# Two transformer-like blocks on eight cores: two heads' keys made earlier, decay factors kept in PSUM, score-weighted rows in plain fp32, two ring places filled earlier, values ahead of a gate

## The chip, the cores and the metric

The kernel runs on all 8 cores of one Trainium2 chip, the same program on each. Each core makes 64 of the 512 output rows and exchanges nothing with the others: it gets the sequence shifted so that its own rows are the last 64 and all earlier rows stand before them. The metric is the time of one execution on the device in microseconds (us), that of the slowest core. Engines: PE (TensorE, matmuls; PEld is its weight load), DVE (VectorE), ACT (ScalarE), POOL (GpSimd), SP (SyncE, which here only issues DMAs). Each has its own instruction stream, in order; they meet through semaphores.

## The reference, cut to what matters

```python
def first_block(x, mem, ...):                       # not touched by the change
    proj = rmsnorm(x, norm_g) @ w_in
    y_a = mlstm(...) * silu(z_a); y_b = pool(...) * silu(z_b); y_c = attention(...) * silu(z_c)
    return rmsnorm(x + concat([y_a, y_b, y_c]) @ w_out, final_norm_g)         # this is x1

def second_block(h, ...):
    p = h @ w_in_2 + b_in                                                     # 9 parts
    a_u, a_v, q, k, v, r, a_low, g_a, g_b = split(p)
    y_a = gelu(a_u) * (tril(w_s) @ layer_norm(gelu(a_v)) + b_s)               # the mixer
    log_f = log_sigmoid(a_low @ w_gate2 + b_gate) / 16
    o = gla(q, k, v, log_f)                  # decayed causal linear attention, 4 heads
    o = o * rsqrt(mean(o * o, per head) + eps)
    y_b = o * norm_g * silu(r)
    m = sigmoid(g_a) * y_a + sigmoid(g_b) * y_b
    h = layer_norm(ALPHA * h + m @ w_out_2)
    f = square(relu(h @ w_ff1)) @ w_ff2                                       # 1024 -> 4096 -> 1024
    return layer_norm(ALPHA * h + f)
```

All in fp32: x is 512 x 1024, w_in_2 1024 x 7184, w_ff1 and w_ff2 4 M elements each.

## The kernel before, in words

The first block (up to about 340 us) makes x1 for all 512 rows. Its products are three f32r matmuls each (`three`, lines 627 to 631: operands split in a high and a low part; high by high, low by high, high by low). The second block, which the change is about, needs from all 512 rows only the keys and the decays, since a core makes just its last 64 rows (`OWN`). The values are never made for all rows: scores times x1 comes first (`weighted_x1`, result `BT`), then that times the value weights (`gla_values`), plus the sums of the scores times the value bias (`PSUMS`, `V_BIAS`).

**PE's program order** is the plain list at the end of the PE stream (lines 1227 to 1263): queries, a_low, keys of head 0 (second half), gate logits, rows product a_u (`rows_product`: 8 chunks x 2 halves of plain fp32 matmuls, the two halves on the two 64-column halves of the array), mixer values a_v, keys of heads 1, 2, 3, g_a, products with past keys, six levels of products inside the own chunk (`level_products`), r, `weighted_x1`, u's transposes, g_b, `mixer`, `gla_values`, warming matmuls, o's transposes, w_out2, statistics, h1's transposes, four ff1 products and four ff2 products. `keys(h, m)` makes half m (256 rows) of head h's keys: 8 chunks x 3 matmuls.

**The key weights** (`KEY_W`) are split high and low by ACT (`key_weights_hi`, L1538) and DVE. **The levels' decay factors** (`LEVEL_E`) are written by DVE (L2319, L2320), exponentiated by ACT (L1673) and multiplied into keys and queries by DVE (L2331), all in SBUF. **`weighted_x1`** uses `three`: ACT and DVE split x1 (`X1H`, `X1L`) and the scores (`SCORES_H`, `SCORES_L`) for it, which takes the room of ring place 7 (`X1H`).

**The weights** of the second block come as 34 loads (numbered 0 to 33 below; 30 of 2 MB, the last four of 1 MB) in a ring of 11 places, all issued by SP in order (`load_own`, L2522). `place_of` says which place a load goes to; it is issued when the place's last block was used by PE. Two extra gates stand in SP's list: loads 12 to 17 wait for the last keys' matmul (`full(sp, ("k2", H - 1))`), and loads from 18 on for the last of `weighted_x1`. The order of the blocks is k2, q2, a_u, a_v, g_a, r, g_b, v2, w_out2, ff1, ff2.

**Banks.** `take`, `give`, `full`, `free` and `drained` hand a PSUM bank from PE to the engine that empties it and back. POOL makes the reciprocal roots and issues three small DMAs behind `own_scores` (L2496 to L2498: value bias, mixer weights `WST`, `BS`); the mixer on PE waits for `WST` and `BS`, and `gla_values` for the value bias.

Of the kernel before, what the change touches and what calls it, by code (L numbers as in the profile page):

```python
# [23 lines left out]
P = 128  # L24
S = 512
D = 1024
# [4 lines left out]
H = 4  # L31
# [68 lines left out]
def own_list():  # L100
# [13 lines left out]
    for name, c0 in (("a_u", 0), ("a_v", D), ("g_a", low0 + THIN), ("r", 4 * D), ("g_b", low0 + THIN + D), ("v2", 3 * D)):  # L114
        stream(name, "w_in_2", c0, D)
# [8 lines left out]
def two_blocks(nc, a, out, m_spill):  # L124
# [42 lines left out]
    for i in (1, 0):  # L167
# [117 lines left out]
             for h, o in enumerate((56, 64, 40, 48))]  # L285
    X1H = at("x1_hi", [P, TT, D], TURNED + 16 * K1, f32r)
    X1L = at("x1_lo", [P, TT, D], A, f32r)
    SCORES_H = at("scores_t_hi", [P, TT, H * OWN], A + 56 * K1, f32r)
    SCORES_L = at("scores_t_lo", [P, TT, H * OWN], A + 71 * K1, f32r)
# [5 lines left out]
    LEVEL_E = at("level_decay", [P, LEVELS, H, OWN], A + 56 * K1)  # L295
# [5 lines left out]
    PSUMS = at("score_sums", [1, H * OWN], A + 70 * K1)  # L301
# [8 lines left out]
    V_BIAS = at("v_bias_row", [1, 2, GW], A + 66 * K1)  # L310
# [32 lines left out]
    with ctx:  # L343
# [46 lines left out]
        x1_rows_hi, x1_rows_lo, scores_hi, scores_lo = (sem(s) for s in ("x1_rows_hi", "x1_rows_lo", "scores_t_hi", "scores_t_lo"))  # L390
        v_bias_in = sem("v_bias_row_in")
# [5 lines left out]
        v_var, vhat_done, u_gated, o_squared, m_ready = (sem(s) for s in ("sg_v_var", "v_hat", "u_gated", "o_squared", "m_t"))  # L397
        half_var, row_var, h1_ready, h2_done = sem("half_row_mean_var"), sem("row_var"), sem("h1_t"), sem("h2_done")
# [154 lines left out]
        place_of += [(7, 10, 3, 2, 5, 6, 4, 9, 0, 1)[(i - LAST_PLACE) % 10] for i in range(LAST_PLACE, len(streams))]  # L553
# [36 lines left out]
        def when_done(key, ready, k):  # L590

            return (ready, 1) if k < KC - 1 else (bank_free[turn[key][0]], 1)
# [9 lines left out]
        def each_token(c):  # L602

            return VC[:, c:c + KC].unsqueeze(2).to_broadcast([P, KC, OWN])

# [6 lines left out]
        def _(pe):  # L612
# [447 lines left out]
            def when(key, ready, x, k):  # L1060

                if k < KC - 1:
                    pe.wait_ge(ready, k + 1)
                else:
                    drained(pe, key)
                return x[:, k, :]

            def residual(dst, x):

                pe.wait_ge(alpha_set, 1)  # L1070
                for j in range(4):
                    for e in range(2):
                        pe.matmul(dst[half(e), tile_of(j)], x(4 * e + j), ALPHA_I[:, :], start=False, stop=False)
# [45 lines left out]

            def mixer_values():  # L1120
# [27 lines left out]
            def level_products():  # L1148

                pe.wait_ge(level_qk, 2)  # L1150
# [38 lines left out]
            def gla_values():  # L1189
# [5 lines left out]
                for g, k0 in own_blocks["v2"]:  # L1195
# [7 lines left out]
                    if k < KC - 1:  # L1203
                        used(last, g)
                        pe.wait_ge(v_bias_in, 16)
                        for h in order:
                            pe.matmul(dst[h % 2][half(h // 2), 0:DV], PSUMS[0:1, OWN * h:OWN * h + OWN], V_BIAS[0:1, h // 2, DV * (h % 2):DV * (h % 2) + DV],
# [21 lines left out]
            keys(0, 1)  # L1229
            drained(pe, "q2")  # L1230
# [4 lines left out]
            keys(1, 1)  # L1235
# [1473 lines left out]
```

## Time and profile before

| | us |
|---|---|
| median of 3 runs | 556.02 |
| lowest and highest of the 3 | 540.94, 572.42 |
| the profiled execution | 541.26 |
| its span, first to last instruction, slowest core (core 6) | 539.3 |
| spans of cores 0 to 7 | 536.5, 530.0, 528.0, 537.7, 539.1, 529.2, 539.3, 529.3 |
| PE busy, DVE, ACT, POOL | 515.6, 311.4, 227.8, 36.0 |
| second block on core 6, from about 340 us | 200 |

PE is busy 96% of the span, but a busy PE is not one that sets the end: what ends last has to be read from the chain of waits and the DMA's share by stretch. Cores 0, 3, 4 and 6 are near 538 us, cores 1, 2, 5 and 7 near 529.

### The profile page before, as it was taken

The page shows a single profiled execution, that of the slowest core. Times are in us where ns is not written, and L with a number is a line of the kernel's source. Part 1 is how long each engine was busy: PE and PEld are TensorE (multiplying, and loading weights), DVE is VectorE, ACT ScalarE, POOL GpSimd, SP SyncE. Part 2 cuts the span into 40 slices and gives each one's busy share as a digit, 9 for nine tenths or more (in the row PEclk, how much of TensorE's full clock was granted, in tenths as well). Part 3 has the DMA queues.
Part 4 walks back from the last instruction along what each step waited for, and adds up shares of the span by engine and source line. Part 5 has one row for each costly group of instructions (what it writes and reads, how often), then busy time and mean ns, then how long its engine had stood idle before and what let it go on. Part 6 is the DMA issues. An engine that isn't in the chain of part 4 may idle for free.

```text
span 539.1 us, 6830 instructions; the slowest of 8 cores (528.0 to 539.3 us)
## 1 busy us (share of the span) xinstructions
PE 515.6 (96%) x2769; PEld 382.3 (71%) x2769; DVE 311.4 (58%) x443; ACT 227.8 (42%) x301; POOL 36.0 (7%) x62
## 2 busy tenths in 40 slices
PE   6799999999999999999999999999999999999964
PEld 5786888888888888888888887863766945533321
DVE  2469767787877876677899768555248222300002
ACT  3577557547744316735355346455343210011000
POOL 0033101000000010000000102100001002000000
PEclk9999999999999999999999999999999999999998
DMA  7795677570422221320286667999949999999992
GB/s 187 223 336 223 164 285 188 95 218 3 154 80 79 78 79 33 111 94 23 103 273 193 115 225 239 329 349 324 338 136 311 306 318 337 306 362 337 343 382 84
DMA packets 14271, 112.69 MB, mean 209 GB/s; under 512 B 2076, under 2 KB 2908, under 8 KB 5536
## 3 DMA queue, kind: packets, MB, share of 16 engines
q1 hardware_dynamic: 12080, 101.21, 54.4%
q0 software_dynamic: 1792, 10.76, 10.0%
q8 instruction: 22, 0.36, 0.3%
q10 hardware_dynamic: 368, 0.28, 0.2%
q14 instruction: 9, 0.07, 0.1%
HBM read 111.98 MB, written 0.27 MB: 208 GB/s over the span
## 4 chain that ended last, share of the span: by engine, by line
PE 82%; DMA 11%; DVE 3%; SPq 1%; issue 1%; ACT 1%; POOL 0%; POOLq 0%; DVEq 0%
PE bank L629 19%; PE bank L631 19%; PE bank L630 19%; PE bank L1052 12%; DMA own_w<-in_w_own 6%; DMA w_raw_vm<-in_w_blocks 3%; PE bank L1131 3%; PE bank L724 2%; DMA w_raw<-in_w_blocks 2%; PE bank L840 2%; PE bank L1200 1%; SPq L2527 1%; DVE w_lo L1732 1%; PE bank L1087 1%; PE bank L1214 1%
## 5 line engine op out<-in xcount | busy, mean ns | idle before, releaser
L629 PE MATMUL bank<-act_t_hi,w_hi 128*128 128x512 f32 x224 | 88.0, 393 | 0.0
L631 PE MATMUL bank<-act_t_hi,w_lo 128*128 128x512 f32 x224 | 87.3, 390 | 0.0
L630 PE MATMUL bank<-act_t_lo,w_hi 128*128 128x512 f32 x224 | 87.2, 389 | 0.0
L1732 DVE TENSOR_TENSOR w_lo<-w_raw,w_hi 128x2048 fp32r<-128x2048 f32 (+2 forms) x25 | 46.4, 1864 | 34.5 <-ACT w_hi L1290 23.5
L631 PEld LDWEIGHTS bank<-act_t_hi,w_lo 128*128 128x128 f32 x224 | 42.0, 188 | 8.9
L630 PEld LDWEIGHTS bank<-act_t_lo,w_hi 128*128 128x128 f32 x224 | 42.1, 188 | 8.5
L629 PEld LDWEIGHTS bank<-act_t_hi,w_hi 128*128 128x128 f32 x224 | 42.1, 188 | 8.5
L2403 DVE BATCH_NORM_STATS2 bn<-bank 128x6 f32<-128x512 f32 x2 | 1.4, 700 | 70.0 <-PE bank L1052 70.0
L1290 ACT ACTIVATE w_hi<-w_raw 128x2048 fp32r<-128x2048 f32 (+1 forms) x19 | 33.7, 1773 | 8.4 <-PE bank L631 7.0
L1052 PE MATMUL bank<-own_w,hidden_t 128*64 128x512 f32 x128 | 28.7, 596 | 4.9 <-DMA own_w<-in_w_own 4.9
L1052 PE MATMUL bank<-own_w,h_t 128*64 128x512 f32 x128 | 28.1, 594 | 0.5 <-DVE h_t L2419 0.5
L1052 PE MATMUL bank<-own_w,x_t_chunk 128*64 128x512 f32 x128 | 28.3, 595 | 0.0
L629 PE MATMUL bank<-w_hi,y_left_hi 128*128 128x512 f32 x72 | 28.2, 392 | 0.0
L631 PE MATMUL bank<-w_hi,y_left_lo 128*128 128x512 f32 x72 | 28.1, 390 | 0.0
L630 PE MATMUL bank<-w_lo,y_left_hi 128*128 128x512 f32 x72 | 28.0, 389 | 0.0
L1052 PEld LDWEIGHTS bank<-own_w,hidden_t 128*64 128x64 f32 x128 | 8.9, 137 | 23.3 <-issue 17.3
L1884 DVE SCALAR_TENSOR_TENSOR qk<-bank,vector_columns_sb,qk 128x511 f32<-128x511 f32 (+2 forms) x24 | 17.9, 748 | 8.2 <-ACT qk L1480 7.6
L1052 PEld LDWEIGHTS bank<-own_w,h_t 128*64 128x64 f32 x128 | 9.8, 137 | 16.8 <-issue 16.2
L1052 PEld LDWEIGHTS bank<-own_w,x_t_chunk 128*64 128x64 f32 x128 | 8.8, 137 | 17.0 <-issue 17.0
L1712 ACT ACTIVATE relu_rows<-bank 128x512 f32<-128x512 f32 x4 | 2.4, 598 | 42.6 <-PE bank L1052 42.6
L1501 ACT ACTIVATE y_left_hi<-y 128x1024 fp32r<-128x1024 f32 x9 | 9.4, 1053 | 22.1 <-PE bank L631 16.7
L629 PE MATMUL bank<-act_t_hi,k_w_hi 128*128 128x256 f32 x64 | 18.6, 290 | 0.0
(395 smaller groups left out, 1106.4 us busy)
## 6 DMA issues: line engine op xcount, KB each, us to landing
own_w<-in_w_own SPq DMA_DIRECT2D x30, 2048.0 KB, 19.6
w_raw<-in_w_blocks SPq DMA_DIRECT2D x19, 1024.0 KB, 5.8
w_vo_sums<-in_vo_quadrants POOLq DMA_DIRECT2D x4, 1024.0 KB, 7.9
w_out_sums<-in_wo_quadrants POOLq DMA_DIRECT2D x4, 1024.0 KB, 9.2
own_w<-in_w_own SPq DMA_DIRECT2D x4, 1024.0 KB, 35.4
w_vo_sums<-in_vo_quadrants SPq DMA_DIRECT2D x3, 1024.0 KB, 6.0
residual<-in_x SPq DMA_DIRECT2D x4, 512.0 KB, 12.2
w_out_sums<-in_wo_quadrants SPq DMA_DIRECT2D x2, 1024.0 KB, 8.8
```

The costliest lines, as they stand in the source:

```text
L629: pe.matmul(dst, lh, rh, start=start, stop=False, skip_group_check=onto)
L630: pe.matmul(dst, lh, rl, start=False, stop=False, skip_group_check=onto)
L631: return pe.matmul(dst, ll, rh, start=False, stop=stop, skip_group_check=onto)
L724: last = pe.transpose(dst[:, tile_of(i)], src(i), IDENT[:, :])
L840: last = pe.matmul(dst[:, c:c + P + 1], PP[h % 2][:, w:w + P], V[:, i, h, :], start=i == 0, stop=i == j)
L1052: last = pe.matmul(dst[half(e), :], x, w[:, kk, 512 * e:512 * e + 512], start=fresh and k == 0, stop=bool(end) and k == KC - 1)
L1087: last = pe.matmul(dst[0:6 * THIN, :], LOW_W[:, k, :], x[:, k, :], start=k == 0 and x is TH, stop=k == KC - 1 and x is TL)
L1131: last = pe.matmul(dst[i][:, :], X1O[:, k, :], w[:, kk, 512 * i:512 * i + 512], start=False, stop=k == KC - 1)
L1290: act.activation(WH[slot_of(n)][:, c0:w], raw_of(n)[:, c0:w], ACT.Copy).then_inc(w_hi, 1)
L1501: act.activation(wo_left(x)[0][:, :, :], wo_left_of(x), ACT.Copy).then_inc(x_hi, 1)
L1732: return dve.tensor_tensor(dst, src, hi.bitcast(f32), ALU.subtract)
L1884: ins = dve.scalar_tensor_tensor(QK[:, c, back:S], b[:, 0:S - back], col(C_CW + 8 * (3 - back) + c), QK[:, c, back:S], ALU.mult, ALU.add)
```

## The change

Key weights of heads 0 and 1 move to the room of ring place 5 and are split behind x1's second turn; head 1's second half of the keys comes right behind head 0's; place 5 and the places after it are then filled without waiting for the last keys' matmul, so that loads 8 to 12 stand ahead of that gate and 13 to 18 behind it. The levels' decay factors live in three PSUM banks. `weighted_x1` takes x1 and the scores as they are (plain fp32), so the four split tensors are gone and place 7 is free earlier; the scores' sums become four matmuls on 32 columns each, with the value bias on rows 0, 32, 64 and 96 of a zeroed tile (one POOL memset and four DMAs in place of one DMA). Value weights are loaded and multiplied ahead of g_b, the gate by g_b is applied to the normed o by halves, w_out2's residual goes ahead of its product, o's and ln1's transposes go by halves, and one run of warming matmuls (`WARM_O`) and one copy in the statistics leave the chain.

```diff
-    for name, c0 in ((... ("r", 4 * D), ("g_b", low0 + THIN + D), ("v2", 3 * D)):
+    for name, c0 in ((... ("r", 4 * D), ("v2", 3 * D), ("g_b", low0 + THIN + D)):
...
-             for h, o in enumerate((56, 64, 40, 48))]
+             for h, o in enumerate((40, 48, 56, 64))]
...
-        place_of = [9, 8, 0, 1, 3, 2, 4, 9, 0, 1, 3, 2]
+        place_of = [9, 8, 0, 1, 3, 2, 4, 9]
+        EARLY_KEYS = len(place_of)
+        place_of += [5, 0, 1, 3, 2]
         LATE = len(place_of)
-        place_of += [5, 6, 4, 9, 0, 1]
+        place_of += [6, 7, 4, 9, 5, 0]
         LAST_PLACE = len(place_of)
-        place_of += [(7, 10, 3, 2, 5, 6, 4, 9, 0, 1)[(i - LAST_PLACE) % 10] ...]
+        place_of += [(10, 1, 3, 2, 6, 7, 4, 9, 5, 0)[(i - LAST_PLACE) % 10] ...]
...
+        def level_decay(i):
+            return bank[(0, 1, 7)[i]][:, :].rearrange("p (l h t) -> p l h t", l=2, h=H)
...
             def weighted_x1():
-                pe.wait_ge(scores_lo, 1)
-                pe.wait_ge(x1_rows_lo, TT)
+                pe.wait_ge(own_scores, 1)
+                for i in range(2): drained(pe, ("past", i))
...
-                        last = three(dst[:, r], X1H[:, j, tile_of(c)], X1L[:, j, tile_of(c)], SCORES_H[:, j, :], SCORES_L[:, j, :],
-                                     j == 0, j == TT - 1)
+                        last = pe.matmul(dst[:, r], RES[:, j, tile_of(c)], PT[:, j, :], start=j == 0, stop=j == TT - 1)
...
-                    pe.matmul(dst[0:1, 0:H * OWN], ONE[:, :], SCORES_H[:, j, :], start=j == 0, stop=False)
-                    last = pe.matmul(dst[0:1, 0:H * OWN], ONE[:, :], SCORES_L[:, j, :], start=False, stop=j == TT - 1)
+                    last = pe.matmul(dst[32 * j:32 * j + 32, 0:H * OWN], ONES[:, 0:32], PT[:, j, :], start=True, stop=True)
...
             keys(0, 1)
+            keys(1, 1)
...
-            keys(1, 1)
...
             turn_own(AU, 4, 6, "u_t")
+            gla_values()
+            mixer()
             rows_product("g_b", 3, own_x, B_GB)
-            mixer()
-            gla_values()
-            keep_warm(WARM_O, 2)
-            for i in range(2): drained(pe, ("o", i))
-            turn_own(ON, 4, 6, "o_t")
-            rows_product("w_out2", 7, ..., between=lambda dst: residual(...))
+            w_out2 = take(7, "w_out2")
+            residual(w_out2, lambda k: X1O[:, k, half(1)], begin=True)
+            for i in range(2):
+                pe.wait_ge(on_ready, i + 1)
+                turn_half(ON, i, (6, 5)[i], "o_t")
+            rows_product("w_out2", 7, ..., onto=w_out2, end="w_out2")
...
+            pe.wait_ge(ln1_rows, 1)
+            turn_half(XN1, 0, 1, "h1_t")
             drained(pe, "w_out2")
-            turn_own(XN1, 4, 1, "h1_t")
+            turn_half(XN1, 1, 5, "h1_t")
...
-                key_weights_hi(0)
-                key_weights_hi(1)
...
                 x1_turned(1)
+                key_weights_hi(0)
+                key_weights_hi(1)
...
-            for j in range(TT):
-                act.activation(X1H[:, j, :], RES[:, j, :], ACT.Copy).then_inc(x1_rows_hi, 1)
...
-            act.activation(SCORES_H[:, :, :], PT[:, :, :], ACT.Copy).then_inc(scores_hi, 1)
...
-            link(dve.tensor_tensor(R[:, :], R[:, :], GB[:, :], ALU.mult))
...
+                dve.tensor_tensor(ON[:, c], ON[:, c], GB[:, c], ALU.mult).then_inc(on_ready, 1)
...
-            pool.dma_start(V_BIAS[:, :, :], a["bias_rows"][...].unsqueeze(0)).then_inc(v_bias_in, 16)
+            pool.memset(V_BIAS[:, :, :], 0.0).then_inc(v_bias_zero, 1)
+            pool.wait_ge(v_bias_zero, 1)
+            for j in range(TT):
+                pool.dma_start(V_BIAS[32 * j:32 * j + 1, :, :], a["bias_rows"][...].unsqueeze(0)).then_inc(v_bias_in, 16)
...
-            for i in range(7, LATE): load_own(i)
+            for i in range(7, EARLY_KEYS): load_own(i)
+            full(sp, ("k2", 1))
+            for i in range(EARLY_KEYS, LATE): load_own(i)
```

Three places in the order of instructions. First SP's queue, loads 7 to 15 before (`own_w5` is ring place 5, and so on; the gate on the last keys stands ahead of the load to place 5):

```order
L2522 DMA own_w9_172<-in_w_own 128x4096
L2522 DMA own_w0_163<-in_w_own 128x4096
L2522 DMA own_w1_164<-in_w_own 128x4096
L2522 DMA own_w3_166<-in_w_own 128x4096
L2522 DMA own_w2_165<-in_w_own 128x4096
L2522 DMA own_w5_168<-in_w_own 128x4096
L2522 DMA own_w6_169<-in_w_own 128x4096
L2522 DMA own_w4_167<-in_w_own 128x4096
```

The same stretch of SP's queue after, where the gate on head 1's keys stands ahead of place 5 and the gate on the last keys ahead of place 6:

```order
L2529 DMA own_w9_172<-in_w_own 128x4096
L2529 DMA own_w5_168<-in_w_own 128x4096
L2529 DMA own_w0_163<-in_w_own 128x4096
L2529 DMA own_w1_164<-in_w_own 128x4096
L2529 DMA own_w3_166<-in_w_own 128x4096
L2529 DMA own_w2_165<-in_w_own 128x4096
L2529 DMA own_w6_169<-in_w_own 128x4096
L2529 DMA own_w7_170<-in_w_own 128x4096
```

The load to place 5 went four loads forward, so five loads instead of four stand between load 7 and the gate on the last keys.

Second, PE from u's transposes to w_out2, before (L1052 with `own_w_166` and `own_w_165` is g_b, L1200 the values, L1214 warming, L1073 the residual):

```order
L1117 MATMUL bank<-ident,u_gelu_rows 128x128 x4
L1037 MATMUL bank<-bias_rows_hi_lo,half_picks 128x512
L1052 MATMUL bank<-own_w_166,x_t_chunk 64x512 x8
L1052 MATMUL bank<-own_w_165,x_t_chunk 64x512 x8
L1184 MATMUL bank<-w_s_t,v_hat 128x64 x8
L1187 MATMUL bank<-w_s_t,ones 128x512
L1200 MATMUL bank<-own_w_168,score_weighted_x_t 64x256 x16
L1207 MATMUL bank<-v_bias_row,score_sums 64x256 x4
L1200 MATMUL bank<-own_w_169,score_weighted_x_t 64x256 x16
L1214 MATMUL bank<-ones 128x128 x10
L1117 MATMUL bank<-ident,o_gated_rows 128x128 x4
L1052 MATMUL bank<-own_w_167,m_t 64x512 x8
```

The same stretch of PE after, from the scores' products on (L1183 is `weighted_x1`, L1187 the sums, L1079 the residual):

```order
L1183 MATMUL bank<-scores_t,residual 128x256 x32
L1187 MATMUL bank<-scores_t,ones 32x256 x4
L1123 MATMUL bank<-ident,u_gelu_rows 128x128 x4
L1211 MATMUL bank<-own_w_164,score_weighted_x_t 64x256 x16
L1218 MATMUL bank<-v_bias_rows,score_sums 64x256 x4
L1211 MATMUL bank<-own_w_166,score_weighted_x_t 64x256 x16
L1195 MATMUL bank<-w_s_t,v_hat 128x64 x8
L1198 MATMUL bank<-w_s_t,ones 128x512
L1043 MATMUL bank<-bias_rows_hi_lo,half_picks 128x512
L1058 MATMUL bank<-own_w_165,x_t_chunk 64x512 x8
L1058 MATMUL bank<-own_w_169,x_t_chunk 64x512 x8
L1079 MATMUL bank<-alpha_ident,x_t_chunk 64x128 x8
```

The values and the mixer went ahead of g_b, the residual out of the middle of w_out2, and the ten warming matmuls are gone.

Third, DVE ahead of x1's second turn, after (before, `k2_w0_lo`, the low part of head 0's key weights, stood right behind the first row):

```order
L1740 TENSOR_TENSOR a_low_w_hi_lo_thrice_98<-thin_w_raw_61,a_low_w_hi_lo_thrice_98 128x24x16
L1740 TENSOR_TENSOR bias_rows_hi_lo_198<-bias_rows_raw_197,bias_rows_hi_199 16x512
L2236 CAST one_78<-ones_58 128x1
L1740 TENSOR_TENSOR gate2_w_hi_hi_lo_208<-gate2_w_raw_207,gate2_w_hi_209 32x512
L2244 TENSOR_TENSOR row_pick_79<-ident_57 48x2
L2244 TENSOR_TENSOR q_half_pick_200<-ident_57 48x128
L2244 TENSOR_TENSOR half_picks_201<-ident_57 48x512
L1740 TENSOR_TENSOR act_t_lo_56<-bank2,act_t_hi_55 128x4x128
L1740 TENSOR_TENSOR act_t_lo_56<-bank3,act_t_hi_55 128x4x128
```

The two last rows empty the banks that PE's next transposes take; one 128x1024 operation less stands ahead of them.

## Rows read from the trace of the kernel before

**Rows 1.** The page, 40 slices of the span: share of the DMA engines, rate.

```profile
DMA  7795677570422221320286667999949999999992
GB/s 187 223 336 223 164 285 188 95 218 3 154 80 79 78 79 33 111 94 23 103 273 193 115 225 239 329 349 324 338 136 311 306 318 337 306 362 337 343 382 84
```

**Rows 2.** The chain of waits from 450 us: start us, us, what.

```profile
450.42 2.43 PE bank L1214 x20
...
454.13 3.65 PE bank L1052 x16
457.79 0.87 PE bank L1073 x16
...
496.46 33.85 DMA own_w<-in_w_own
...
530.35 1.96 PE bank L1052 x8
```

**Rows 3.** Waits of PE from 496 us: us in total, times, longest.

```profile
PE bank L1052 <- DMA own_w<-in_w_own: 5.2, 4, 2.2
```

**Rows 4.** Stretches of core 6: length, engines' busy us, PE clock, DMA share, GB/s.

```profile
366.00:392.00 26.00, 26.00 (x125) 16.32 (x121) 10.93 (x21) 11.26 (x15) 0.74 (x2) 1.00 0.90 323
392.00:400.00 8.00, 8.00 (x56) 6.04 (x57) 1.90 (x1) 2.93 (x4) 0.00 (x0) 1.00 0.17 35
...
410.00:520.00 110.00, 104.48 (x631) 53.71 (x629) 20.79 (x40) 13.90 (x22) 5.54 (x11) 1.00 1.00 332
520.00:531.00 11.00, 9.67 (x44) 3.03 (x46) 0.00 (x0) 0.00 (x0) 0.00 (x0) 1.00 0.67 281
```

**Rows 5.** The same view of core 7.

```profile
392.00:400.00 8.00, 8.00 (x73) 5.41 (x70) 7.11 (x7) 3.68 (x7) 0.00 (x0) 1.00 1.01 424
...
410.00:520.00 110.00, 104.86 (x619) 52.62 (x618) 13.37 (x34) 10.10 (x19) 3.81 (x8) 1.00 0.97 322
```

**Rows 6.** SP's queue in order of time, loads 7, 8 and 9, 11, 12 and 13.

```profile
353.54 0.33 SPq L2522 DMA_DIRECT2D own_w<-in_w_own  x1
364.78 3.76 SPq L2522 DMA_DIRECT2D own_w<-in_w_own  x2
382.79 0.33 SPq L2522 DMA_DIRECT2D own_w<-in_w_own  x1
397.18 0.80 SPq L2522 DMA_DIRECT2D own_w<-in_w_own  x2
```

**Rows 7.** The chain of waits, a_u's and a_v's products on PE.

```profile
361.16 7.02 PE bank L1052 x32
368.83 13.93 PE bank L1131 x32
```

**Rows 8.** PE in order of time around the score-weighted rows; in brackets idle before.

```profile
418.82 0.35 PE L629 MATMUL bank<-scores_t_hi,x_hi 128*128 128x256 f32 x1 [0.27 <-issue]
...
430.41 0.28 PE L1175 MATMUL bank<-scores_t_hi,one 128*1 128x256 f32 x1
...
431.32 0.60 PE L1117 MATMUL bank<-ident,u_gelu_rows 128*128 128x128 f32 x4
```

**Rows 9.** ACT, DVE and PE in order of time at four places of the path.

```profile
334.31 1.16 PE L724 MATMUL bank<-ident,residual 128*128 128x128 f32 x8 [0.52 <-DVE act_t_lo L1732]
...
439.41 0.60 ACT L1702 ACTIVATE gate_b_rows<-bank 128x512 f32<-128x512 f32 x1 [6.21 <-PE bank L1052]
440.11 0.69 DVE L2375 TENSOR_TENSOR r_silu_rows<-r_silu_rows,gate_b_rows 128x512 f32<-128x512 f32 x1 [5.93 <-ACT gate_b_rows L1702]
...
465.21 0.81 DVE L2415 TENSOR_SCALAR ln_rows<-bank,row_mean_var_rstd,rstd 128x512 f32<-128x512 f32 x1 [0.97 <-POOL rstd L2444]
```

**Rows 10.** DMA issues of POOL: KB each, median us from issue to landing.

```profile
b_s_all<-in_b_s_own POOLq DMA_DIRECT2D x1, 256.0 KB, 16.8
...
v_bias_row<-in_bias_rows POOLq DMA_DIRECT2D x1, 4.0 KB, 7.4
```

**Rows 11.** POOL in order of time, the first issue behind the scores.

```profile
415.45 0.60 POOL L2496 DMA_DIRECT2D v_bias_row<-in_bias_rows  x1 [29.51 <-DVE scores_t L2355]
```

More of the change, by code:

```diff
@@ L113, in own_list @@
     stream("q2", "w_in_2", 2 * D, GW)
-    for name, c0 in (("a_u", 0), ("a_v", D), ("g_a", low0 + THIN), ("r", 4 * D), ("g_b", low0 + THIN + D), ("v2", 3 * D)):
+    for name, c0 in (("a_u", 0), ("a_v", D), ("g_a", low0 + THIN), ("r", 4 * D), ("v2", 3 * D), ("g_b", low0 + THIN + D)):
         stream(name, "w_in_2", c0, D)
@@ L1072, in residual @@
                     for e in range(2):
-                        pe.matmul(dst[half(e), tile_of(j)], x(4 * e + j), ALPHA_I[:, :], start=False, stop=False)
+                        pe.matmul(dst[half(e), tile_of(j)], x(4 * e + j), ALPHA_I[:, :], start=begin and j == 0, stop=False)
             def own_x(k):
@@ L1118, in turn_own, with turn_half @@
                 give(last, key)
+            def turn_half(src, i, b, key):
+                dst = take(b, (key, i))
+                for j in range(2):
+                    last = pe.transpose(dst[:, tile_of(j)], src[:, tile_of(2 * i + j)], IDENT[:, :])
+                give(last, (key, i))
             def mixer_values():
@@ L1244, in _ @@
             turn_own(AU, 4, 6, "u_t")
+            gla_values()
+            mixer()
             rows_product("g_b", 3, own_x, B_GB)
-            mixer()
-            gla_values()
-            keep_warm(WARM_O, 2)
-            for i in range(2): drained(pe, ("o", i))
-            turn_own(ON, 4, 6, "o_t")
-            rows_product("w_out2", 7, lambda k: when("o_t", m_ready, MT_, k), between=lambda dst: residual(dst, lambda k: X1O[:, k, half(1)]))
+            w_out2 = take(7, "w_out2")
[3 more added lines that the diff above has]
+                turn_half(ON, i, (6, 5)[i], "o_t")
+            rows_product("w_out2", 7, lambda k: when("o_t", m_ready, MT_, k), onto=w_out2, end="w_out2")
             keep_warm(WARM_STATS, 2)
@@ L1655, in _ @@
             keys(0)
+            keys(1)
             b = full(act, "q_t")
@@ L1668, in _ @@
             act.activation(DECAY[:, :, :], DECAY[:, :, :], ACT.Exp, scale=1 / TEMP).then_inc(decay_exp, 1)
-            keys(1)
             keys(2)
@@ L1698, in _ @@
             b = full(act, "sums")
-            ins = act.activation(PSUMS[:, :], b[0:1, 0:H * OWN], ACT.Copy)
+            ins = act.activation(PSUMS[:, :], b[:, 0:H * OWN], ACT.Copy)
             free(ins, "sums")
-            b = full(act, "g_b")
-            ins = act.activation(GB[:, :], b[:, :], ACT.Sigmoid)
-            free(ins, "g_b")
             for i in range(2):
@@ L1707, in _ @@
                                accum_out=OSQ[:, i:i + 1]).then_inc(o_squared, 1)
+            b = full(act, "g_b")
+            act.activation(GB[:, 0:DV], b[:, 0:DV], ACT.Sigmoid).then_inc(gb_sigmoid, 1)
+            free(act.activation(GB[:, DV:], b[:, DV:], ACT.Sigmoid), "g_b")
             for g in range(FF + 1):
@@ L2356, in _ @@
                               AX.X, ALU.add).then_inc(own_scores, 1)
-            for i in range(2): drained(dve, ("past", i))
-            dve.wait_ge(scores_hi, 1)
-            lower(SCORES_L[:, :, :], PT[:, :, :], SCORES_H[:, :, :]).then_inc(scores_lo, 1)
-            x1_rows_lower(TT - 1)
             drained(dve, "a_u")
@@ L2393, in _ @@
                 free(ins, ("o", i))
-            b = full(dve, "o_t")
+            for i in range(2): drained(dve, ("o", i))
+            for i in range(2):
+                c = slice(256 * i, 256 * i + 256)
+                if i == 0:
+                    dve.wait_ge(gb_sigmoid, 1)
+                else:
+                    drained(dve, "g_b")
+                dve.tensor_tensor(ON[:, c], ON[:, c], GB[:, c], ALU.mult).then_inc(on_ready, 1)
             drained(dve, "u_t")
             for k in range(KC):
-                dve.scalar_tensor_tensor(MT_[:, k, :], turned_rows(b)[:, k // 4, k % 4, :], col(C_GN + k), YA[:, k, :],
+                b = full(dve, ("o_t", k // 2 % 2))
+                dve.scalar_tensor_tensor(MT_[:, k, :], half_turned(b, k), col(C_GN + k), YA[:, k, :],
                                          ALU.mult, ALU.add).then_inc(*when_done("o_t", m_ready, k))
```

83 lines of the change are left out of this document (38 added, 45 removed).

## Prediction

> **What bounds the kernel now.** I read the page's DMA rows first. In the last third the 16 DMA engines are full, slice after slice, at 306 to 382 GB/s, with one hole: the slice of 136 GB/s (391 to 404 us) [rows 1]. The chain of waits then says what the end hangs on: from 496.46 it is 33.85 us of DMA for ring weights, and behind it only the product of the last 1 MB load, 1.96 us from 530.35, which ends at 532.31 [rows 2]. The waits of PE put a size on it: 5.2 us in all, in four pieces [rows 3]. So two clocks run side by side to the end: the stream of weights, landing at 530.31, and PE, which without those waits would end at 532.31 - 5.2 = 527.1. The stream is 5 us the later one, so it is the bound, and PE is close behind.
>
> The stretches show where the stream lost time. From 410 to 520 us core 6 has a DMA share of 1.00 and 332 GB/s; from 366 to 392 it is 0.90; from 392 to 400 it is 0.17, 35 GB/s, that is 6.6 of 8 us idle [rows 4]. SP's queue says why: load 11 went out at 382.79, and 12 and 13 only at 397.18, together, when the gate on the last keys opened; nothing was left to move in between [rows 6]. From there to the end the queue is never empty.
>
> **The change part by part.** The sum is made for core 6 of the profiled execution, 541.26 us with a span of 539.3.
>
> *The stream.* Five loads instead of four now stand between load 7 and the gate on the last keys. The first of them waits for head 1's keys, which PE now makes right behind head 0's. That product is 24 matmuls; 96 of the same form took 430.41 - 418.82 = 11.59 us [rows 8], 0.121 each, so it takes 2.9 us. It ends just ahead of q's transposes and a_u, so about 361.7, where load 7 (issued 353.54) is still in flight [rows 6]. The other four follow a_u's and a_v's blocks, which come 2.9 - 0.5 = 2.4 us later than before (the 0.5 is below): 367.2 and 370.6 for those of 364.78 and its neighbour, 385.2 for that of 382.79 [rows 6]. A 2 MB load is 2.097 MB at 332 GB/s [rows 4], 6.3 us. Five of them behind load 7, done at about 366, run to 397.7, each issued ahead of its turn. So the engines have work until the gate opens at about 396.7, and one load more is behind them. Everything behind the gate starts 0.5 us earlier and is 6.3 us shorter: the stream ends at 530.3 - 6.8 = 523.5. Bounds: 6.6 us of idle is all the hole has [rows 4], and 2.6 more (0.10 of 26 us) lie ahead of it, so the gain is at most 9.2; at least it is nothing, if the engines do not run faster in total.
>
> Do the later loads stay ahead of it? Load 18 no longer waits for `weighted_x1`; load 19 does, at about 432, and its turn comes at about 438 (399 + 6.3 a load). The order of the values and g_b was changed in the list of loads too, so their places come free in the order they are wanted.
>
> *PE up to the end of the scores.* (a) x1's second turn waited 0.52 us for DVE [rows 9]; one 128x1024 split less stands ahead there: -0.5. The two splits moved behind that turn finish on DVE about 339, and the keys want them at 340.3; that cover of 1.3 us is thin, and if it is gone the keys are late by what is missing. (b) Head 1's keys move, 0. (c) `weighted_x1`: 32 plain fp32 products of 128 x 128 by 256 columns instead of 96. The nearest row is a_v: 16 plain fp32 products of 512 columns on the full array in 13.93 us [rows 7], 0.87 each, so 0.435 for 256 columns and 13.9 in all instead of 11.6: +2.3. Lower end 0 (three passes of 0.121), upper end +16 (0.87 each if columns did not matter); I take 2.3, since a_u's products, with half the array's columns each, keep the same rate of two for 0.88 [rows 7]. (d) The sums took 431.32 - 430.41 = 0.91 us [rows 8]. Four fp32 products on 32 columns of the array each take 0.44 if they run beside each other, 1.74 if one after the other; a_u's two halves do run beside each other, so -0.5, upper end +0.8. (e) The 0.27 us that PE idled ahead of the scores [rows 8] ended with the split tensors: -0.3. The splits themselves (4 + 1 on ACT and DVE each) lay beside g_a and r and cost nothing more.
>
> The level decays in PSUM are six DVE products where there were two, perhaps 0.6 us longer; they lie beside g_a, 7 us long as a_u is [rows 7], and end ahead of the level products.
>
> *From the scores to ff1.* (f) The values now start as soon as the last copy of `BT` is out (0.7 us on DVE), with sums and u's transposes as cover: +0.2, where g_b's 7 us covered it before. (g) Before, 454.13 - 450.42 = 3.7 us lay between the values' end and w_out2, and w_out2 holds 0.87 of residual [rows 2]. Now g_b is last, and between it and w_out2 lie half a sigmoid and half a multiply (0.60 and 0.69 for whole ones [rows 9]), transposes and the first m_t, about 1.8 us, with the residual under it: -1.9 - 0.9 = -2.8. (h) The rows of ln1 go by halves (0.81 for the whole [rows 9]), their transposes too, and one copy is off the chain: -0.8. Sum for PE: -0.5 + 2.3 - 0.5 - 0.3 + 0.2 - 2.8 - 0.8 = -2.4, so PE alone would end at 527.1 - 2.4 = 524.7.
>
> *The end.* The stream at 523.5 plus the last product's 2.0 is 525.5, later than 524.7; so the last product ends at 525.5 instead of 532.3, 6.8 earlier. The second statistics lose their copy, -0.2. Forecast: 541.26 - 7.0 = **534.3 us**, 1.3% faster. A measurement of this kernel can tell about 2%, 10.8 us, from no change.
>
> **A rule weighed.** Rows 5 show core 7 at 424 GB/s in the 8 us in which core 6 draws 35, and at 322 when both stream; so the two share something, and the hole was not empty for core 7. The Trainium skill, HBM Reference, section Specifications, says the two cores of a pair share their memory's bandwidth, about 425 GB/s alone and about 358 each when both run; the trace agrees on the first and lies lower on the second. By it core 7 loses its 100 GB/s over 7 us, 0.7 MB, and runs 2.2 us longer beside core 6, which then has 2.2 us less at the faster rate of its lone end: 0.6 us, 534.9 instead of 534.3.
>
> **The rivals.**
> 1. *The hole belongs to the pair.* If what counts is the two cores' sum (332 + 322 = 654 GB/s [rows 4, 5]), the hole wasted only 654 - 459 = 195 GB/s over 8 us, 1.6 MB, 2.4 us. For it: core 7's 424. Against it: core 6 is the later one, and its own queue was empty. Then 541.26 - 2.4 - 0.2 = 538.7.
> 2. *PE's clock.* Without ten warming matmuls PE has about 1.8 us of light work ahead of w_out2. Should the clock fall from 2.4 to 1.2 GHz there, w_out2's 7.1 us double: PE ends at 531.8, time 540.6. Against it: the granted clock is 1.00 in every stretch of rows 4, in spite of the four waits.
> 3. *The other side: POOL's queue.* Four small DMAs and a memset now stand ahead of `WST` and `BS`, and the values wait for all four. One took 7.4 us to land [rows 10]. One after the other they take 29.6 from about 416.6 (415.45 [rows 11] with the memset, less 0.5), so 446.2, and the values want them at 436.8: 9.4 us of wait. `BS` lands 9.4 later still (16.8 against 7.4 [rows 10]), 455.6, and the mixer waits another 5 to 6. PE ends at 539.8, 7.5 later than before: 548.8, slower. It decides once these waits pass 7.6 us, PE's lead over the old end. Against it: 256 KB needed only about 5 us behind the one ahead of it, 4 KB should need less.
> 4. *More than planned*: the stream gains the whole 9.2 us and (c) costs nothing. The stream ends at 521.1, the last product at 523.1, PE alone at 522.4: 541.26 - 9.4 = 531.9. For it: the 0.90 of 366 to 392 [rows 4] is idle time too. Against it: 0.435 stands in two shapes, and the gate on the last keys stays.
>
> **How the numbers follow.** Forecast 0.67, rivals 1 to 4: 0.11, 0.06, 0.05, 0.11. The likeliest case's own range is 531.5 (PE's end, with (c) at its low end) to 537 (half of (d), (f) and (g) missed, which PE's 0.8 us of lead no longer hides). The median shown, 556.02, lies 14.8 above the profiled execution, and the lowest run, 540.94, beside it; a median of the changed kernel may lie as much above the forecast, 549. That and rival 3 set the upper end, rival 1 and 2 lie inside: 531 to 549. Faster by over 2% (under 530.4): 0.12, rival 4 with what the scatter of the runs adds; slower by over 2% (above 552.1): 0.04, rival 3 with 0.8 us more on each of its four landings; within 2%: 0.84.
>
> **What would show it.** Right: a DMA share near 1.00 from 366 to 520 with no hole near 395, SP issuing a load at about 361.7 and five ahead of 397; the score products 13.9 us; under 2 us from g_b's end to w_out2; ff1 starting near 465; the last load landing near 523.5. Wrong: a wait of the values or the mixer on POOL's DMAs, a granted clock under 0.9 in ff1, key products waiting for their low parts near 340, or a hole that has moved behind a later gate (load 19, near 432).

## The result, and the profile after

The changed kernel takes 534.22 us, median of 6 runs (533.86 to 535.84); the kernel before, run beside it, 540.94 us at its lowest. The ratio is 0.9864, 95% interval 0.983 to 0.9897: 1.4% faster, and clear of no change. Some executions, of any of these kernels, are disturbed on a die and some per cent longer; the median of 556.02 shown at first holds such runs, every ratio leaves them out, and so do the medians given below.

The profiled execution takes 534.35 us, its longest core (core 1) 532.1. The chain of waits of core 1 (start us, us, what), where the same steps stood in [rows 2]:

```profile
444.83 7.04 PE bank L1058 x32
453.87 7.09 PE bank L1058 x32
...
465.50 13.95 PE bank L1058 x64
...
494.71 28.54 DMA own_w<-in_w_own
523.29 1.96 PE bank L1058 x8
```

The last load lands at 523.3 instead of 530.3, and the last product ends at 525.25 instead of 532.31. PE's waits from 496 us say how far the stream still leads (before 5.2 us in four pieces [rows 3]):

```profile
PE bank L1232 <- DVE mean_var L2405: 1.0, 1, 1.0
PE bank L1058 <- DMA own_w<-in_w_own: 0.5, 1, 0.5
```

Without its 0.5 us of waiting PE would end at 524.75. On core 1 the stream is still the later one, but by under 1 us. On the other three cores that are behind in their pair (2, 4 and 7) PE waits for no weights in this stretch: their transfers end at 520.0, 521.0 and 521.0 (read to half a us), their last products at 523.8, 523.9 and 524.8, 58.98 us behind the start of ff1 on each. There PE sets the end. SP's queue (start us, us, what), loads 8, 12 and then 13 with 14; beside [rows 6], five loads and not four stand ahead of the pair at 397:

```profile
361.46 0.33 SPq L2529 DMA_DIRECT2D own_w<-in_w_own  x1
...
385.04 0.33 SPq L2529 DMA_DIRECT2D own_w<-in_w_own  x1
...
396.71 0.80 SPq L2529 DMA_DIRECT2D own_w<-in_w_own  x2
```

The stretches of core 1 (columns as in [rows 4]; the last three numbers are PE clock, DMA share, GB/s), and three of 2 us within the third:

```profile
341.00:366.00 25.00, 24.87 (x176) 19.28 (x177) 11.17 (x15) 12.13 (x20) 1.71 (x3) 1.00 0.99 334
366.00:392.00 26.00, 26.00 (x115) 14.65 (x112) 10.82 (x21) 13.08 (x17) 1.02 (x2) 1.00 1.00 366
392.00:400.00 8.00, 8.00 (x55) 5.71 (x55) 2.37 (x3) 2.15 (x4) 0.00 (x0) 1.00 0.48 172
...
410.00:520.00 110.00, 109.21 (x599) 54.26 (x599) 18.14 (x39) 11.64 (x21) 7.93 (x15) 1.00 1.00 333
...
394.00:396.00 2.00, 2.00 (x19) 2.00 (x18) 0.00 (x0) 0.00 (x0) 0.00 (x0) 1.00 0.16 66
396.00:398.00 2.00, 2.00 (x13) 1.06 (x13) 0.37 (x1) 1.28 (x3) 0.00 (x0) 1.00 0.02 8
398.00:400.00 2.00, 2.00 (x12) 0.66 (x10) 2.00 (x3) 0.86 (x2) 0.00 (x0) 1.00 0.81 246
```

The hole near 395 has not gone: 4.2 of the 8 us are idle where 6.6 were. Much of the gain lies ahead of it, which the same view of the kernel before shows, first core 6, then core 7, its neighbour:

```profile
341.00:366.00 25.00, 24.87 (x168) 17.91 (x168) 11.71 (x15) 13.68 (x23) 1.27 (x3) 1.00 0.93 330
```

```profile
341.00:366.00 25.00, 24.87 (x120) 13.26 (x117) 13.55 (x15) 15.26 (x23) 0.00 (x0) 1.00 0.90 299
366.00:392.00 26.00, 26.00 (x158) 19.04 (x158) 7.41 (x20) 9.48 (x10) 0.74 (x2) 1.00 0.66 234
```

and after it core 0, the neighbour of core 1:

```profile
341.00:366.00 25.00, 24.87 (x135) 14.79 (x132) 10.80 (x14) 15.80 (x24) 0.00 (x0) 1.00 0.98 320
366.00:392.00 26.00, 26.00 (x140) 17.36 (x140) 9.88 (x22) 7.22 (x9) 1.02 (x2) 1.00 0.88 299
392.00:400.00 8.00, 8.00 (x73) 5.41 (x70) 3.87 (x8) 1.77 (x5) 0.00 (x0) 1.00 0.99 385
```

For the longest core alone: idle DMA time from 341 to 400 was 0.07 x 25 + 0.10 x 26 + 0.83 x 8 = 11.0 us and is 0.01 x 25 + 0.52 x 8 = 4.4, 6.6 less, of which 2.5 in the hole and 4.1 ahead of it. How it divides depends on the core: between core 0 before (shares 0.98, 0.91 and 0.13) and core 7 after (1.00, 1.00 and 0.52) it is 3.1 in the hole and 2.8 ahead of it. For the pair: it moved 25 x 629 + 26 x 557 + 8 x 459 = 33.9 MB in these 59 us and now moves 25 x 654 + 26 x 665 + 8 x 557 = 38.1; 4.2 MB more are 6.4 us at the 654 GB/s of [rows 4, 5]. Both accounts give the 7.0 us that the stream's end moved, within 0.6, so they do not tell which of the two is the right one.

PE itself, in order of time (idle before in brackets):

```profile
418.01 14.08 PE L1183 MATMUL bank<-scores_t,residual 128*128 128x256 f32 x64
432.02 0.64 PE L1187 MATMUL bank<-scores_t,ones 128*32 128x256 f32 x8
432.59 0.66 PE L1123 MATMUL bank<-ident,u_gelu_rows 128*128 128x128 f32 x4
433.58 3.67 PE L1211 MATMUL bank<-own_w,score_weighted_x_t 128*64 128x256 f32 x32 [0.33 <-issue]
...
452.89 0.77 PE L1130 MATMUL bank<-ident,o_gated_rows 128*128 128x128 f32 x4 [0.17 <-DVE o_gated_rows L2394]
453.87 7.09 PE L1058 MATMUL bank<-own_w,m_t 128*64 128x512 f32 x32 [0.20 <-DVE m_t L2398]
```

### The profile page after: what moved, and what is told of

Same layout as the page of the kernel before. It is cut to its first block, busy times and chain, and to the rows that moved or that the text cites. A ratio compares the mean times of both kernels' runs of the same rounds, so it can differ in the third digit from the quotient of the medians.

```text
span 532.1 us, 6733 instructions; the slowest of 8 cores (522.1 to 532.1 us)
## 1 busy us (share of the span) xinstructions
PE 513.9 (97%) x2717; PEld 380.9 (72%) x2717; DVE 306.0 (58%) x444; ACT 223.7 (42%) x299; POOL 39.0 (7%) x66
## 4 chain that ended last, share of the span: by engine, by line
PE 85%; DMA 10%; SPq 2%; DVE 2%; ACT 1%; issue 0%; POOLq 0%; POOL 0%; DVEq 0%
PE bank L635 19%; PE bank L637 19%; PE bank L636 18%; PE bank L1058 12%; DMA own_w<-in_w_own 5%; DMA w_raw_vm<-in_w_blocks 3%; PE bank L1183 3%; PE bank L1144 3%; PE bank L730 2%; DMA w_raw<-in_w_blocks 2%; PE bank L846 2%; PE bank L1211 1%; SPq L2534 1%; DVE w_lo L1740 1%; PE bank L1093 1%; PE bank L1115 1%
```

## The experiments

Each kernel is the changed kernel with further edits; ratios are to the kernel before, run beside it. First, what a measurement tells: the changed kernel again.

> The changed kernel once more, unaltered, to see what a measurement can tell. If the step of the prediction holds that a measurement tells about 2%, the median may come out anywhere from 524 to 545 us and the interval of the ratio to the kernel before reaches 1. If instead single runs of the changed kernel agree within 0.4%, as its first six (533.9 to 535.8) do, the median is 533.5 to 535.5 and the ratio's interval stays below 0.992.

Measured 534.66 us (534.15 to 535.35), ratio 0.9879 (0.9855 to 0.9902). Single runs agree within 0.3%. A difference of 1.3% is told. The chain of its longest core (core 3) ends on PE, with no load in it:

```profile
496.50 7.02 PE bank L1058 x32
504.10 1.02 PE bank L1079 x16
505.13 20.62 PE bank L1058 x96
```

A third time, beside other kernels:

> The changed kernel unaltered, beside the two below. Every theory: 534.2 to 535.0.

Measured 535.10 (533.78 to 538.16), ratio 0.9898 (0.9867 to 0.993): 0.1 above the range expected, with one run 3 us over the others; differences of 1 or 2 us between these kernels are not told. In these two profiles PE waits for weights on one of the eight cores that are behind, 0.9 us, and on the other seven not at all.

**The ring's order undone, all of PE's edits kept.**

```diff
-        place_of += [5, 0, 1, 3, 2]
+        place_of += [0, 1, 3, 2]
         LATE = len(place_of)
-        place_of += [6, 7, 4, 9, 5, 0]
+        place_of += [5, 6, 7, 4, 9, 0, 1]
...
-            full(sp, ("k2", 1))
             for i in range(EARLY_KEYS, LATE): load_own(i)
```

> The changed kernel with the ring's old order: four loads (places 0, 1, 3, 2) and not five ahead of the gate on the last keys, place 5 behind it. PE's work is untouched. Theory A (the gain is the stream's filled hole): the hole near 395 returns, some 5 to 6.6 us of idle DMA, the last load lands near 529.5 instead of 523.25, PE waits 4.5 to 6 us for ring weights near the end, time 539 to 541. Theory B (the gain is PE's shorter list, the stream was hidden): the hole returns but PE waits under 1 us, time 534 to 535.

Measured 541.52 (539.85 to 542.52), ratio 0.9998 (0.9982 to 1.0015): the whole gain is gone. Core 0, PE's waits from 496 us, and the stretches around the hole:

```profile
PE bank L1058 <- DMA own_w<-in_w_own: 6.5, 3, 2.6
```

```profile
366.00:392.00 26.00, 26.00 (x118) 15.22 (x115) 10.82 (x21) 12.18 (x16) 1.02 (x2) 1.00 0.89 321
392.00:400.00 8.00, 8.00 (x51) 5.12 (x51) 3.25 (x4) 2.14 (x4) 0.00 (x0) 1.00 0.38 111
```

The 0.89 is next to the 0.90 of [rows 4], and 5.0 of the 8 us of the hole are idle. PE has all its edits and waits 6.5 us for weights. Theory A stands, B falls.

**The ring's order kept, PE's list mostly undone**: the split tensors are back (in the room of place 7), g_b stands ahead of the values, and ten warming matmuls ahead of o's transposes.

```diff
-        place_of += [6, 7, 4, 9, 5, 0]
+        place_of += [6, 4, 9, 5, 0]
...
-                        last = pe.matmul(dst[:, r], RES[:, j, tile_of(c)], PT[:, j, :], start=j == 0, stop=j == TT - 1)
+                        last = three(dst[:, r], X1H[:, j, tile_of(c)], X1L[:, j, tile_of(c)], SCORES_H[:, j, :], SCORES_L[:, j, :],
+                                     j == 0, j == TT - 1)
...
-            gla_values()
-            mixer()
             rows_product("g_b", 3, own_x, B_GB)
+            mixer()
+            gla_values()
...
+            keep_warm(10, 2)
             for i in range(2):
                 pe.wait_ge(on_ready, i + 1)
```

> The ring's new order with PE's list as before the change where it can be: split score-weighted rows, g_b ahead of the values, ten warming matmuls ahead of o's transposes (the level decays in PSUM, the halves and the residual's place stay as changed). Theory A (the filled hole is the gain): last load near 523.5, time 534 to 535.7. Theory B (PE's edits are the gain): time 539 to 541.

Measured 534.09 (533.15 to 535.66), ratio 0.9878 (0.9833 to 0.9924): the gain does not need the fp32 products, nor the values ahead of g_b. What the order of the loads is worth with a PE as slow as before, this run does not show. From a_u's start to ff1 its PE takes 102.03 us (core 2), no more than the 102.17 of the changed kernel (core 1): the three f32r products save what g_b ahead of the values costs. The kernel before takes 106.17, of which 2.9 are head 1's keys, that now lie ahead of a_u. The run for that is the kernel with warming matmuls further down: its PE takes 103.88, over the 103.3 of the old list without these keys, and it is still faster than the kernel before (0.9905, 0.9871 to 0.9938). So without the new order nothing of the gain is left, and with it a clear gain stays even with PE's old length. This run's chain on core 2 ends as that of the changed kernel on core 1:

```profile
495.20 28.31 DMA own_w<-in_w_own
523.55 1.96 PE bank L1063 x8
```

**Is PE level with the stream?** g_b goes back ahead of the values, without the warming matmuls (the middle part of the diff above, with ACT's list and the list of loads in the same order).

> The changed kernel with g_b back ahead of the values (the mixer between them, as before), in PE's list, in ACT's list and in the list of loads; no warming matmuls. PE then idles from the values' end to w_out2 for the norm of o: term (g) of the prediction, 1.9 us of it. Theory C (PE and the stream are level after the change, so either alone sets the end): PE ends 1.9 us later, time 536 (535.3 to 537). Theory A (the stream alone sets the end): PE's loss is taken out of its lead over the stream, time within 0.6 of 534.2. Rival 2 of the prediction (the clock falls behind a pause): the granted clock under 0.9 behind the values and w_out2 at up to 14 us instead of 7.1, time 540 or more.

Measured 537.13 (536.64 to 537.81), ratio 0.9924 (0.99 to 0.9948): 2.5 us more than the 534.66 of the same chip, so PE alone can move the end. More than the 1.9 expected, and the trace shows a second part that rival 2 had named. Core 0 in order of time, and its clock in the stretch behind:

```profile
455.53 0.77 PE L1130 MATMUL bank<-ident,o_gated_rows 128*128 128x128 f32 x4 [2.27 <-DVE o_gated_rows L2394]
456.50 8.78 PE L1058 MATMUL bank<-own_w,m_t 128*64 128x512 f32 x32 [0.20 <-DVE m_t L2398]
```

```profile
457.00:462.00 5.00, 5.00 (x18) 1.84 (x16) 0.70 (x4) 0.00 (x0) 2.17 (x4) 0.66 0.99 357
```

`w_out2` takes 8.78 us instead of 7.09, at a mean granted clock of 0.66 from 457 to 462, between the two levels of 2.4 and 1.2 GHz. From a_u's start to ff1 that makes 105.57 us instead of 102.17, and the profiled execution takes 537.81, 3.5 more than that of the changed kernel. On six other cores `w_out2` takes 8.1 to 8.8 us; on core 4, behind the same wait of 2.27, it takes 7.09 at a clock of 1.00. So the clock falls behind this wait on seven of eight cores. The test of that reading, the same kernel with the last part of the diff above:

> The kernel with g_b ahead of the values, and with ten warming matmuls (2.4 us) in PE's wait of 2.3 us ahead of o's transposes. With g_b ahead alone w_out2 took 8.1 to 8.8 us instead of 7.1 at a granted clock of 0.66 to 0.86 behind that wait. If the idle time lowers the clock, the clock stays 1.00 and w_out2 takes 7.1: time 535.2 to 536.2, about 1.3 less than without. If the clock falls for another reason, w_out2 stays at 8.1 to 8.8 and the time at 537.

The same views of its core 0:

```profile
454.37 2.50 PE L1225 MATMUL bank<-ones 128*128 128x128 f32 x20
456.71 0.77 PE L1130 MATMUL bank<-ident,o_gated_rows 128*128 128x128 f32 x4
457.68 7.09 PE L1058 MATMUL bank<-own_w,m_t 128*64 128x512 f32 x32 [0.20 <-DVE m_t L2399]
```

```profile
457.00:462.00 5.00, 4.80 (x25) 1.99 (x25) 1.63 (x8) 0.00 (x0) 2.18 (x4) 1.00 1.01 341
```

With matmuls in the wait `w_out2` takes 7.09 on all eight cores, clock 1.00, and core 0 needs 103.88 us from a_u's start to ff1 instead of 105.57. The time, 535.6 (534.7 to 537.23), ratio 0.9905 (0.9871 to 0.9938), is 1.5 lower as expected, but the two intervals overlap (the profiled execution is the one of 537.23, whose core 0 comes to a_u 1.2 us later): what the clock does is shown by the trace, the gain in time is not shown.

**Either limit alone, then both.** First the stream: a_v's products go behind the keys of heads 2 and 3, so the gate opens while loads are in flight.

```diff
-            mixer_values()
             for h in (2, 3):
                 for m in range(2): keys(h, m)
+            mixer_values()
...
-        place_of += [5, 0, 1, 3, 2]
+        place_of += [5, 0, 1]
         LATE = len(place_of)
-        place_of += [6, 7, 4, 9, 5, 0]
+        place_of += [6, 7, 3, 2, 4, 9, 5, 0]
```

> The changed kernel with the products of a_v behind the keys of heads 2 and 3 instead of ahead of them, so that the last keys end about 14 us earlier and the gate on them opens with loads still in flight; the ring's places follow the new order in which they come free. PE's work is the same in sum. The hole that is left (share 0.48 from 392 to 400, 4.2 us of idle) should go and the last load land 3 to 4.2 us earlier, near 519.5. Theory C (level): only PE's wait of 0.5 us for ring weights goes, time 533.7 (533.2 to 534.4). Theory A (the stream sets the end): time 530 to 531.2. If the decays come late for the keys now, PE waits ahead of the products with past keys, up to 2 us, time 536.

Measured 534.95 (534.87 to 535.17), ratio 0.9884 (0.9856 to 0.9913). Core 4: the hole is shut, and PE has a new wait and none for weights:

```profile
392.00:400.00 8.00, 8.00 (x23) 3.11 (x24) 1.27 (x2) 1.19 (x2) 0.00 (x0) 1.00 0.99 322
```

```profile
PE bank L1138 <- ACT k L1654: 0.9, 1, 0.9
```

a_v's sums wait for banks 4 and 5 to be emptied of the keys, 0.9 us that I had not seen coming; so this run does not tell the theories apart by its time. Its trace does: core 4's transfers end at 521.5, and its last product, with no wait for weights, only at 525.9. PE sets the end there, against theory A. Without that wait (`take(4 + i, ...)` becomes `take(2 + i, ...)`):

> a_v behind the keys as before, its sums in banks 2 and 3 so that the 0.9 us of wait for the keys' copies goes. Theory C: the stream ends near 521.9, PE alone at 524.8, so PE sets the end: time 533.6 to 534.4, 0.3 to 0.6 below the changed kernel. Theory A (the stream alone sets the end): 532.5 to 533.2, 1.3 below.

Measured 534.5 (533.57 to 535.04), ratio 0.9874 (0.9852 to 0.9896), beside 535.10: as the changed kernel. Theory A's 1.3 us less is not there. On cores 3 and 4 the transfers end at 519.0 and 516.0 and PE, which waits for no weights, at 524.5 and 523.2. On core 7, the longest, the last load lands at 523.6 and not at 521.9, although the hole is shut, so there the stream was not shortened. Of the 158 GB/s that the longest core gains in the hole (172 to 330) its neighbour gives up 53 (385 to 332); where the rest goes was not found. Then PE alone: the split score-weighted rows (first two parts of the diff of the ring alone).

> The changed kernel with the score-weighted rows as before: x1 and the scores split in high and low parts by ACT and DVE, three f32r products instead of one fp32, 11.6 us instead of 14.0 on PE; the high part of x1 stands in ring place 7 again, so place 7 is filled only behind these products; five loads still stand ahead of the gate on the last keys. Theory C (PE and the stream are level): PE gets 2.4 us shorter and waits that much for ring weights at its end instead; last load lands at 523 to 524, time 533.8 to 534.8. Theory PE (only PE counts by now): 531.9 to 532.4.

Measured 534.69 (534.37 to 536.71), ratio 0.9894 (0.9861 to 0.9927). PE's waits, core 3:

```profile
PE bank L1063 <- DMA own_w<-in_w_own: 2.2, 1, 2.2
```

From a_u's start to ff1 PE saves 1.8 us (100.33 for 102.17), not 2.4, and on cores 3 and 5, the two longest, it waits 2.2 and 3.1 for weights instead, as theory C has it; on cores 1 and 7 it waits 0.5 and 0.9. Place 7 comes free later here, which by itself can delay the stream, so the run shows that the saving is lost on the longest cores and not how much of that is the old limit. Both together:

> The two one-sided kernels together: a_v's products behind the keys of heads 2 and 3, now in banks 2 and 3 so that they do not wait 0.9 us for the keys' copies, and the split score-weighted rows with PE 2.4 us shorter. Theory C (level): neither alone gained, both together do; the stream ends near 521.9 as it did with a_v late, plus the last product's 2.0 is 523.9 against 525.25 now: time 532.3 to 533.6. A third limit (something else sets the end): 534.2 or more.

Measured 534.71 (534.52 to 535.87), ratio 0.989 (0.9867 to 0.9913): a miss. Core 0 shows why, in a stretch that should have been full:

```profile
366.00:392.00 26.00, 26.00 (x141) 17.40 (x138) 15.30 (x26) 14.83 (x20) 0.00 (x0) 1.00 0.92 331
392.00:400.00 8.00, 8.00 (x28) 3.00 (x28) 1.85 (x4) 4.20 (x6) 0.74 (x2) 1.00 0.82 276
```

Place 7 holds x1's high part again, so one load and not two goes out at the gate, and the engines idle between loads that come one by one. With that part in place 9, and the order of a_v late, the stretches are full (0.99 and 0.98 on core 0):

```diff
-    X1H = at("x1_hi", [P, TT, D], TURNED + 16 * K1, f32r)
+    X1H = at("x1_hi", [P, TT, D], EXTRA, f32r)
...
+        place_of += [6, 7, 3, 2, 4, 5, 0]
...
+            full(act, "g_a")
             for j in range(TT):
                 act.activation(X1H[:, j, :], RES[:, j, :], ACT.Copy).then_inc(x1_rows_hi, 1)
```

> Both limits shortened at once, in another way than before: a_v behind the keys with all places of that kernel's order, and the split score-weighted rows with x1's high part in ring place 9 (free when g_a ends, load 18 comes to it behind the score products) instead of place 7, so that two loads go out together when the gate on the last keys opens. Theory C (PE and the stream are level, each alone worth nothing): the stream ends near 521.9 as with a_v late alone, the last product at 523.9 and PE alone at 522.9, time 532.4 to 533.6, 1.0 to 2.0 below the changed kernel of the same call. If the copies of x1, which now start only behind g_a, are late, PE waits for them ahead of the score products and the gain is less by that wait. A third limit: no gain, 534.2 to 535.0.

Measured 533.39 (533.07 to 535.27), ratio 0.9861 (0.984 to 0.9883), beside 535.10 and 0.9898 (0.9867 to 0.993) of the changed kernel. It is faster than the kernel before, clearly; than the changed kernel by 1.7 us in the medians, as theory C expected, but the intervals overlap. From a_u's start to the last product's end its four cores behind take 159.6, 161.0, 160.5 and 160.7 us; the changed kernel takes 161.15 where PE does not wait. By the traces the gain is 0.2 to 1.6 us. Core 0:

```profile
494.26 28.24 DMA own_w<-in_w_own
522.54 1.96 PE bank L1063 x8
```

## Why the prediction was right, and where it was wrong

**Right: what bound the kernel before, and what lifts it.** The stream's last load was forecast for 523.5 and landed at 523.25 on core 1; the last product for 525.5, it ended at 525.25; the time for 534.3, it is 534.22. That the ring's order carries this is shown by the kernel that undoes it (0.9998). Of the 7.06 us by which the last product ends earlier, 1.8 are there at the start of ff1 and 5.3 behind it, where PE waited for weights.

**Right on one core of four: which limit ends last now.** The forecast had the stream 0.8 us behind PE. So it is on core 1; on cores 2, 4 and 7, and on seven of eight in the repeats, PE waits for no weights and sets the end. The time fits all the same because the two forecasts lay 0.8 us apart. PE alone, 524.7 for 524.75, fits by two errors. It needs 58.98 us from ff1 to the end where it does not wait; if that holds for the kernel before too, its end without waits was 467.26 + 58.98 = 526.2 and not 527.1. And the steps to ff1 gave 1.8 instead of 2.4.

**Wrong: the last step, from the sum to the chances.** The sum said 1.3% faster. The text then set what a measurement tells at 2%, 10.8 us, with no row behind it, put 0.84 on a time within 2%, as one that can't be told from no change, and let the median of 556.02 pull the upper end to 549. The ratio did fall within 2%, and yet it is clear of no change: 0.9864, 0.983 to 0.9897. The step took the spread of three runs of the kernel before for the resolution of a comparison. The runs showed in its place: three sets of the changed kernel within 2.0, 1.2 and 4.4 us, an interval of 0.34% on either side, and the kernel before, in the runs on which the experiments' ratios rest, at 539.6 to 542.9, around the profiled 541.26 and not around 556. A sum made against the profiled execution had to be held against runs like it; then 7 us were a gain that shows, and most of the chance belonged on a change that is measured as faster. By the shown median the same 534.3 would even be 3.9% faster, against the 1.4% measured. The lower end of the likeliest case, 531.5, had a slip too: it let PE's end set the time with (c) at nothing, where the stream, at 525.5 in the same working, would still have held it.

**Mis-sized: where the stream gains.** The forecast let the five loads run at 332 GB/s until 397.7, past the gate, and so filled the hole. They ran at 334 and then 366 (the stretches of core 1 above) beside a neighbour at 299, and were nearly done by 394. (Core 0, which is ahead, has its own hole in that time, a share of 0.11 from 386 to 388, and core 1 draws 401 to 451 GB/s from 386 to 392.) The gate opened at 396.71 as forecast, and the share was back at 0.81 in 398 to 400. So the hole shrank by 2.5 us instead of 6.3, and 4.1 came from 341 to 392, of which the working had 2.6 in its upper bound only and the rest nowhere. Two errors, one of each sign, and a sum that fits by luck. (Between cores 0 and 7, above, it is 3.1 and 2.8.)

**PE's terms**, by the chains of the two kernels, first before (core 6), then after (core 1). The two cores come to x1's first turn together, at 330.00 and 330.09, so their later times compare:

```profile
397.57 7.02 PE bank L1052 x32
...
411.53 7.02 PE bank L1052 x32
...
462.09 1.31 PE bank L1214 x10
...
467.26 13.95 PE bank L1052 x64
```

```profile
397.10 7.02 PE bank L1058 x32
...
411.06 7.02 PE bank L1058 x32
...
460.95 1.31 PE bank L1225 x10
```

| step | forecast | measured |
|---|---|---|
| (a) to the start of g_a | -0.5 | the wait of 0.52 is gone; 397.57 to 397.10, -0.5 |
| (c), (d), (e): end of r to u's transposes | +1.5 | 431.32 - 418.55 = 12.8 to 432.59 - 418.08 = 14.5, +1.7 |
| (f), (g): u's transposes to w_out2's end | -2.6 | 30.8 to 28.4, -2.4 |
| (h): to ff1 | -0.8 | 5.2 to 4.55, -0.6 |
| sum at the start of ff1 | -2.4 | 467.26 to 465.50, -1.8 |

(c) is 14.0 us for 13.9 forecast, half the columns at half the price, 0.44 for 256 and 0.87 for 512. (d) is 0.57 to 0.64 and not 0.44: four products on 32 columns do run beside each other, with 0.1 to 0.2 of overhead. The gap from g_b to `w_out2` is 2.0 for 1.8. By themselves, in the ring's old order, these terms did not move the end (0.9998); with the new order PE sets it on most cores, and they count.

**The rivals.** *1, the pair:* its accounting fits as well as the core's own, but its stretch was too short. It priced 8 us, where 195 GB/s were missing; against what it draws now the pair also lacked 25 and 108 GB/s in the 51 us ahead of it, and with them the account gives 6.4 us, not 2.4. The Trainium skill, HBM Reference, section Specifications, has the two cores of a pair share their memory, about 425 GB/s for one alone and about 358 for each of two. The trace agrees that they share, with 385 to 424 where the other pauses and 654 for both, less than twice the 358 of the Trainium skill; the 0.6 us by which that rule moved the forecast is below what these runs tell. *2, the clock:* not in the changed kernel, 1.00 in every stretch shown; but real one edit away, 8.1 to 8.8 us for 7.09 behind 2.3 us of idle on seven of eight cores. g_b behind the values avoids it, and so do ten warming matmuls; that the kernel before needed its own for this is not shown. *3, POOL's queue:* its four landings took 8.0 us at the median, from an issue at 416, and the values waited for none of them: the only idle time there is the 0.33 us of "issue". *4, more than planned:* its first half happened in part, the share of 1.00 from 366 to 392; (c) was not free, 14.0 us for 11.6.

**What stays open.** How much of the 1.7 us between the medians the version with both limits shortened really gains over the changed kernel; and how much of a hole on one core of a pair is lost. With the last 4.2 us shut, the transfers of the cores above end anywhere from 516.0 to 523.0; in the three profiles of the changed kernel they end from 519.0 to 523.0 on the cores behind.

## What to carry to other kernels

Where two limits are within a few us of each other, price both to the end and treat a change to one as worth only the distance to the other; here PE's edits, 1.8 us at ff1, were worth nothing while the stream ended later. Look for the later limit on every core that is behind and in a repeat, not on one core. Count a queue's idle time over the whole run up to a gate and for the neighbour that shares the memory, not only where the share is lowest. And judge a forecast by the spread of the runs that a ratio rests on, 0.2 to 0.8% here.

## What the runs showed of the hardware that was not expected

In every pair one core is ahead from x1 to the end, by 6.4 to 10.0 us in the spans of both kernels: after the change cores 0 and 1 span 523.3 and 532.1, and core 0's last product starts at 514.59, core 1's at 523.29. From 320 to 341 the core ahead draws 367 to 382 GB/s in these two profiles, the other 209 to 235. From there both take the same time within 1 us (a_u's start to the last product's end: 161.1 on core 6, 161.9 on core 1), so the metric is that of the core behind. What puts one core ahead was not tried.

2.3 us in which PE waits can cost more than themselves: the 7.09 us product behind them took 8.1 to 8.8 us on seven of eight cores, and 7.09 on all eight where ten matmuls filled the wait.

From an issue to a full stream passes about 2 us even with every engine free: issued at 396.71, share 0.02 up to 398, 0.81 from 398 to 400. Where the place-7 kernel issues its loads one at a time, the share is 0.82 from 392 to 400; that it is this time that is lost at each of them is likely, and not shown.
